# A decoder layer on eight cores: opening in two token halves with roots as columns, one operand sum moved to GpSimd, conditioning sums moved into the key turning

## The diff under test

The first half of x's tokens is loaded and squared ahead of the conditioning weights, the second behind four of them. The squares are no longer added on VectorE: TensorE takes them as the stationary side and one column of the mean matrix as the moving side, so that the mean squares of 86 tokens stand in 86 partitions, six columns a half. The root and the inverse are taken on these columns, written into diagonal matrices and spread over the partitions by six more products; each block of x is then scaled with the result read from PSUM. The third and fourth conditioning pairs each come one up product later, the operators 3 to 5 are loaded ahead of the first raw block, and T1's low part is made earlier. GpSimd makes the sum T3 = B22 - B12, and VectorE makes the low part of B22 that GpSimd made before. In heads 1 to 3 the conditioning sum `wq` comes before turn_keys, `wu` in its middle and (heads 1 and 2) `kT` before the score arguments. The load of the block that takes the place freed by a score product waits for the last turned keys too.

```diff
-LO_AT = (1, 2, 3, 4, 5, 6, 7, 8)
+LO_AT = (1, 2, 3, 4, 6, 7, 8, 9)
 H_AT = {key: n + 1 for n, key in enumerate(H_ORDER)}
-LO_COUNT = {"B11": 4, "B21": 8, "T1": 9, "T2": 10, "T3": 11, "T4": 12}
-T_MADE = {"T1": 1, "T3": 2, "T2": 3, "T4": 4}
+LO_COUNT = {"B11": 4, "T1": 5, "B21": 9, "T2": 10, "T3": 11, "T4": 12, "B22": 13}
+NC, CT = 6, TH // 6
+T_MADE = {"T1": 1, "T2": 2, "T4": 3}
+T_USED = {"T1": 1, "T3": 2, "T2": 3, "T4": 3}
...
-    for n in range(NU):
-        add(("mean", 0, n), n)
-    for r in range(4):
-        add(("ada", 2 * r), 4)
-        add(("ada", 2 * r + 1), 5)
-        add(("adaT", 2 * r), 6)
-        add(("adaT", 2 * r + 1), 7)
-        if r in (1, 2):
-            add(("up", *UPS[r - 1]))
-    for t, (i, b) in enumerate(UPS[2:]):
+    def token_roots(half):
+        add(("mean", 0, half), 4 * half)
+        add(("rr", half), 4 * half, 4 * half + 1)
+
+    def ada_pair(r):
+        for g in (2 * r, 2 * r + 1):
+            add(("ada", g), 6)
+        for g in (2 * r, 2 * r + 1):
+            add(("adaT", g), 7)
+
+    token_roots(0)
+    ada_pair(0)
+    ada_pair(1)
+    add(("up", *UPS[0]))
+    token_roots(1)
+    add(("up", *UPS[1]))
+    ada_pair(2)
+    add(("up", *UPS[2]))
+    ada_pair(3)
+    for t, (i, b) in enumerate(UPS[3:]):
...
-        sq0 = [ar.put(f"x_squares{s}", [P, T], at=x_place["B22"] + 4 * T * s) for s in range(3)]
-        rr0 = ar.put("rr0", [P, T], at=x_place["B22"] + 12 * T)
+        sq0 = ar.put("x_squares", [P, KT, TH], at=x_place["B22"])
+        diag = ar.put("root_diag", [P, 2, NC, CT], at=x_place["T1"])
+        rcol = ar.put("root_cols", [P, 2, NC], at=x_place["T1"] + 8 * TH)
...
+            if kind == "score":
+                sp.wait_ge(*keys_turned(H - 1))
...
-                for k in range(KT):
-                    sp.dma_start(x0[:, k, :], I["xT"][k]).then_inc(x_in[k].sem, 16)
+                def x_load(half):
+                    c = slice(TH * half, TH * half + TH)
+                    for k in range(KT):
+                        if half:
+                            sp.wait_ge(*x_squared(k + 1))
+                        sp.dma_start(x0[:, k, c], I["xT"][k][:, c]).then_inc(x_in[k].sem, 16)
+
+                x_load(0)
                 for g in range(4):
                     ada_load(sp, g)
                 for q in range(2):
                     early_load(q)
+                x_load(1)
                 for g in range(4, 6):
                     ada_load(sp, g)
                 early_load(2)
                 for g in range(6, LEAD_G):
                     ada_load(sp, g)
-                early_load(3)
+                for q in range(3, EARLY):
+                    early_load(q)
                 raw_load(0)
-                for q in range(4, EARLY):
-                    early_load(q)
                 raw_load(1)
...
-                pool.wait_ge(*x_hi_done(HI_COUNT["B22"]))
-                pool.tensor_tensor(x_lo["B22"][:, :, :], x_part("B22"), x_hi["B22"][:, :, :].bitcast(F32), ALU.subtract).then_inc(*x_pool.up())
+                pool.wait_ge(*h_made(2 * KT))
+                pool.wait_ge(*done("ada", LEAD_G - 1))
+                pool.tensor_tensor(x_raw["T3"][:, :, :], x_part("B22"), x_part("B12"), ALU.subtract).then_inc(*x_pool.up())
...
-                for k in range(KT):
-                    act.wait_ge(*x_in[k](16))
-                    if k >= 3:
-                        act.wait_ge(*x_sq_added(k - 2))
-
-                    act.activation(sq0[k and 1 + k % 2][:, :], x0[:, k, :], ACT.Square).then_inc(*squared.up())
-                for n, (t0, w) in enumerate(UNITS):
-                    act.wait_ge(*done("mean", 0, n))
-                    act.activation(rr0[:, t0:t0 + w], ps[:, n, 0:w], ACT.Sqrt, bias=eps_col[:, 0:1]).then_inc(*rms_done.up())
+
+                def x_squares(half):
+
+                    if half:
+                        act.wait_ge(*done("mean", 0, 0))
+                    for k in range(KT):
+                        act.wait_ge(*x_in[k](16 * half + 16))
+                        act.activation(sq0[:, k, :], x0[:, k, TH * half:TH * half + TH], ACT.Square).then_inc(*(squared if half else x_squared).up())
+
+                def token_root(half):
+                    act.wait_ge(*done("mean", 0, half))
+                    act.activation(rcol[0:CT, half, :], ps[0:CT, 4 * half, 0:NC], ACT.Sqrt, bias=eps_col[0:CT, 0:1]).then_inc(*rms_done.up())
+
+                x_squares(0)
+                token_root(0)
...
-                ada_copy(act, 4)
-                ada_copy(act, 5)
+                x_squares(1)
+                token_root(1)
                 for k in range(4):
                     shifted(k, 1)
                 s_copy(0)
+                ada_copy(act, 4)
+                ada_copy(act, 5)
                 shifted(4, 0)
                 shifted(5, 0)
                 op_high(2)
+                x_high("T1")
+                s_copy(1)
+                shifted(4, 1)
+                shifted(5, 1)
                 ada_copy(act, 6)
                 ada_copy(act, 7)
-                shifted(4, 1)
-                shifted(5, 1)
-                s_copy(1)
-                op_high(3)
                 for half in range(2):
                     shifted(6, half)
                     shifted(7, half)
-                x_high("T1")
+                op_high(3)
                 op_high(4)
...
-                for k in range(1, KT):
-                    dve.wait_ge(*squared(k + 1))
-                    if k > 1:
-                        dve.wait_ge(*x_sq_added.now())
-                    dve.tensor_tensor(sq0[0][:, :], sq0[0][:, :], sq0[1 + k % 2][:, :], ALU.add).then_inc(*x_sq_added.up())
-                for n, (t0, w) in enumerate(UNITS):
-                    dve.wait_ge(*rms_done(n + 1))
-                    dve.reciprocal(rr0[:, t0:t0 + w], rr0[:, t0:t0 + w]).then_inc(*rr_done.up())
-
-                def scaled(k):
+                def root_diags(half):
+
+                    dve.wait_ge(*rms_done(half + 1))
+                    link(dve, dve.reciprocal(rcol[0:CT, half, :], rcol[0:CT, half, :]), rr_done)
+                    dve.scalar_tensor_tensor(out=diag[0:CT, half, :, :], in0=bc(ident[0:CT, 0:CT], 1, NC), scalar=float(D),
+                                             in1=bc(rcol[0:CT, half, :], 2, CT), op0=ALU.mult, op1=ALU.mult).then_inc(*rr_done.up())
+
+                def scaled(k, half):
+
                     if k == 0:
-                        dve.wait_ge(*rr_done(NU))
-                    dve.tensor_tensor(x0[:, k, :], x0[:, k, :], rr0[:, :], ALU.mult).then_inc(*t0_done.up())
+                        dve.wait_ge(*done("rr", half))
+                    xs = x0[:, k, TH * half:TH * half + TH].rearrange("p (a n) -> p a n", a=2)
+                    dve.tensor_tensor(xs, xs, ps[:, 4 * half:4 * half + 2, 0:U], ALU.mult).then_inc(*t0_done.up())
...
+                root_diags(0)
+                for k in range(4):
+                    scaled(k, 0)
                 pair_factors(0)
-                for k in range(3):
-                    scaled(k)
+                for k in range(4, KT):
+                    scaled(k, 0)
                 x_low_k("B11", 0)
-                scaled(3)
                 x_low_k("B11", 1)
                 pair_factors(1)
                 op_low(dve, 0)
                 for k in (2, 3):
                     x_low_k("B11", k)
                 op_low(dve, 1)
-                scaled(4)
-                scaled(5)
+                root_diags(1)
+                for k in range(KT):
+                    scaled(k, 1)
                 pair_factors(2)
-                scaled(6)
-                scaled(7)
                 dve.wait_ge(*h_made(H_AT[3, 1]))
                 t_raw("T1", x_part("B12"), x_part("B11"), ALU.subtract)
                 op_low(dve, 2)
+                x_low("T1")
                 pair_factors(3)
                 for k in (4, 5):
                     x_low_k("B21", k)
                     part_sum(kind, 0)
                 for k in (6, 7):
                     x_low_k("B21", k)
-                dve.wait_ge(*h_made(2 * KT))
-                dve.wait_ge(*done("ada", LEAD_G - 1))
-                t_raw("T3", x_part("B22"), x_part("B12"), ALU.subtract)
                 op_low(dve, 4)
-                dve.wait_ge(*t_made(2))
+                dve.wait_ge(*x_pool(5))
                 t_raw("T2", x_raw["T3"][:, :, :], x_part("B11"), ALU.add)
                 op_low(dve, 5)
-                x_low("T1")
                 op_low(dve, 6)
-                dve.wait_ge(*t_made(3))
+                dve.wait_ge(*t_made(2))
                 t_raw("T4", x_raw["T2"][:, :, :], x_part("B21"), ALU.subtract)
                 x_low("T2")
...
                         x_low("T4")
                         op_low(dve, 9)
+                        x_low("B22")
...
                     for a in range(4):
+                        if a == 2:
+                            mid_turn("wu", h)
                         for b in range(4):
...
```

(88 more changed lines are left out.)

## The computation

```python
# one layer; D_MODEL 1024, D_FF 2816, 1024 prompt positions and 8 x 8 sample positions
cs = silu(c)
ada = (cs @ w_ada + b_ada)                      # 9 shift / scale / gate vectors a sequence
h = modulate(rmsnorm(x, g_ffn1), sh1, sc1)      # (x * rsqrt(mean(x*x) + eps) * g) * (1 + sc1) + sh1
x = x + 0.5 * gt1 * ((silu(a) * b) @ w_ffn1_out)   # a, b = split(h @ w_ffn1_in)
h = modulate(rmsnorm(x, g_mix), sh2, sc2)
z = h @ w_in                                    # u, v, q, k, v_m, o, gates, g_a, g_b
qk = silu(causal_conv(z[q and k]))              # then mLSTM, 4 heads, chunks of 128
x = x + gt2 * ((sigmoid(g_a) * y_gmlp + sigmoid(g_b) * y_mlstm) @ w_out)
x = x + 0.5 * gt3 * swiglu(modulate(rmsnorm(x, g_ffn2), sh3, sc3))
y = modulate(rmsnorm(x, g_final), shf, scf)
```

## Where the time went without the edit

| | |
|---|---|
| median of 3 runs | 1260.94 us |
| the profiled execution's own time | 1265.83 us |
| its span, slowest core (core 1) | 1264.1 us |
| spans of the cores | 1251.7 to 1264.1 us |
| TensorE busy | 1199.6 us (95%) |
| VectorE busy | 915.3 us (72%) |
| TensorE busy, 60 to 80 us / 80 to 100 us | 14.09 / 16.19 us |
| VectorE busy, 60 to 80 us / 80 to 100 us | 19.67 / 16.59 us |
| granted clock, 80 to 100 us / 1000 to 1020 us | 0.81 / 0.81 |
| TensorE busy, 140 to 600 us | 457.68 of 460 us |

### Profiler output for the unedited kernel

One profiled execution on the slowest core, in us unless ns is written; L12 is line 12 of the kernel. 1 busy time (PEld: TensorE's weight loads), 2 busy tenths in 40 slices (PEclk: granted clock), 3 DMA queues, 4 the chain that ended last, 5 costly groups with the idle time before them and its releaser, 6 DMA issues.

```text
span 1264.1 us, 23530 instructions; the slowest of 8 cores (1251.7 to 1264.1 us)
## 1 busy us (share of the span) xinstructions
PE 1199.6 (95%) x9717; PEld 1169.7 (93%) x9717; DVE 915.3 (72%) x1641; ACT 420.8 (33%) x728; POOL 55.9 (4%) x51
## 2 busy tenths in 40 slices
PE   2779999999999999999999999999999989999997
PEld 1679999999999999999999999989989879999997
DVE  4787899999999998858999799856854756550003
ACT  4752222232222222334345354442331232220001
POOL 0110000000000000000012032030000000000000
PEclk9889999999999999999999999999999989999999
DMA  8817466764767566898763632734554555599950
GB/s 271 250 34 193 136 166 162 189 145 166 176 147 190 143 164 142 248 297 253 215 184 94 185 134 68 247 122 167 143 213 127 169 184 119 201 333 303 309 186 19
DMA packets 67146, 227.38 MB, mean 180 GB/s; under 512 B 8408, under 2 KB 9560, under 8 KB 54368
## 3 DMA queue, kind: packets, MB, share of 16 engines
q1 hardware_dynamic: 67040, 225.88, 61.3%
HBM read 202.76 MB, written 23.09 MB: 179 GB/s over the span
## 4 chain that ended last, share of the span: by engine, by line
PE 81%; DMA 8%; DVE 7%; SPq 3%; issue 1%; ACT 1%; DVEq 0%; ACTq 0%
PE ps L2374 19%; PE ps L2375 19%; PE ps L2376 19%; PE ps L2391 14%; PE ps L2707 3%; DMA dw_raw<-in_down_stream 3%; DMA op_raw<-in_up_stream 2%; PE ps L2601 1%; SPq L857 1%; DMA g_ops<-g_t 1%; DMA mid_raw<-in_ada_tiles 1%; DMA r<-in_down_stream 1%; DVE x_lo_T L1689 1%; PE ps L2533 1%; DVE dw_lo L1837 1%
## 5 line engine op out<-in xcount | busy, mean ns | idle before, releaser
L2374 PE MATMUL ps<-x_hi_T,op_hi 128*128 128x258 f32 x704 | 200.9, 285 | 7.1 <-DVE op_lo L892 6.2
L2375 PE MATMUL ps<-x_lo_T,op_hi 128*128 128x258 f32 x704 | 201.0, 286 | 0.0
L2376 PE MATMUL ps<-x_hi_T,op_lo 128*128 128x258 f32 x704 | 199.4, 283 | 0.0
L2374 PE MATMUL ps<-dg_hi,dw_hi 128*128 128x258 f32 x616 | 176.2, 286 | 5.7 <-DVE dg_lo L1839 4.4
L2375 PE MATMUL ps<-dg_lo,dw_hi 128*128 128x258 f32 x616 | 175.0, 284 | 0.0
L2376 PE MATMUL ps<-dg_hi,dw_lo 128*128 128x258 f32 x616 | 175.0, 284 | 0.0
L2374 PE MATMUL ps<-x_hi_B,op_hi 128*128 128x258 f32 x528 | 151.7, 287 | 7.0 <-issue 2.2
L2375 PE MATMUL ps<-x_lo_B,op_hi 128*128 128x258 f32 x528 | 150.8, 286 | 0.0
L2376 PE MATMUL ps<-x_hi_B,op_lo 128*128 128x258 f32 x528 | 150.5, 285 | 0.0
L2374 PEld LDWEIGHTS ps<-x_hi_T,op_hi 128*128 128x128 f32 x704 | 134.7, 191 | 7.9 <-issue 6.5
L2376 PEld LDWEIGHTS ps<-x_hi_T,op_lo 128*128 128x128 f32 x704 | 134.4, 191 | 0.0
(11 more groups left out here) (303 smaller groups left out, 2570.6 us busy)
## 6 DMA issues: line engine op xcount, KB each, us to landing
w_one<-in_w_stream SPq DMA_DIRECT2D x61, 1024.0 KB, 20.6
tile_raw<-in_ada_tiles SPq DMA_DIRECT2D x56, 512.0 KB, 4.9
up_raw<-in_up_stream SPq DMA_DIRECT2D x22, 1024.0 KB, 7.9
dg_raw<-g_ops SPq DMA_DIRECT2D x77, 258.0 KB, 3.8
mid_raw<-in_ada_tiles SPq DMA_DIRECT2D x32, 512.0 KB, 4.0
dw_raw<-in_down_stream SPq DMA_DIRECT2D x44, 256.0 KB, 4.6
g_ops<-hid SPq DMA_DIRECT2D x33, 258.0 KB, 3.7
g_ops<-g_t SPq DMA_DIRECT2D x33, 258.0 KB, 7.9
```

The source lines that it names most:

```text
L2374: pe.matmul(out, sh, mh, start=(first and j == 0), stop=False, skip_group_check=more)
L2375: pe.matmul(out, sh, ml, start=False, stop=False, skip_group_check=more)
L2376: ins = pe.matmul(out, sl, mh, start=False, stop=(last and j == end), skip_group_check=more)
```

## Forecast, written ahead of the run

The prediction took the opening (late conditioning weights, then VectorE) and one stall in the heads as what matters, TensorE being nearly always busy between. Gains of 3 + 4 + 1 + 6.6 + 1.4 = 16 us gave 1245 us, range 1235 to 1255.

## Timing with the edit

New time over old: 1.0138, so slower.

The changed kernel takes 1276.22 us (median of 4 runs, 1275.01 to 1280.07); the kernel before took 1260.44 us in the same comparison. The ratio is 1.0138, with a 95% interval of 1.0113 to 1.0163: slower by 1.4%, where 16 us faster was forecast.

The account below looks back on a forecast made before the run.

Parts of the forecast that it names:

- What bounds the opening: First 140 us: an earlier first product gains little before all conditioning weights land; from about 58.9 us VectorE is the limit.
- The sum of the prediction: Whole kernel: 3 + 4 + 1 + 6.6 + 1.4 = 16 us saved, from 1260.9 to 1245 us.
- contrary case: Opening and heads: means products and half-row loads delay 10 us, sums hold keys some 5 us a head: 1270 us; slower, chance 0.03.
- First B21 product 3 us earlier: Opening, near 58.9 us: operator 3 loaded ahead of a raw block, fourth conditioning pair after product (1, 2), gains 3 us.
- Relief of VectorE, 4 us of TensorE's wait for low parts and 1 us of clock: Opening after the first B21 product: less VectorE work cuts 4 us of TensorE's 8.0 us op_lo wait, plus 1 us clock.
- The stall in the heads, 8 us: Heads, 1,009 to 1,016 us: earlier conditioning sums remove TensorE's 6.6 us wait for c_pr and some 1.4 us of clock.

## Looking back

### Why the prediction was wrong

The kernel became 16 us slower (1276.2 us for 1260.4), where 16 us faster was forecast. The main cause is the opening: on the median core the down stage starts 25.9 us later than before. The largest part of it that the runs isolated is the way in which the mean squares are made. TensorE multiplies all eight blocks of squares by a single column, 96 instructions for each half of the tokens, for 14.21 and 11.02 us, and the conditioning pairs and up products that stand behind them in its order wait. With the squares added on VectorE again these stretches took 1.89 and 1.92 us and the down stage started 10.4 us earlier; with the second half's products issued twice, for 14.6 us more, it started 13.6 us later.

The traces say where the 25.9 us went. Until the down stage TensorE is not idle for longer than before but for less time, 31.6 us in place of 40.8. It is busy for longer: 22.0 us more with the means, 5.7 us with spreading the roots over the partitions, 4.5 us more with the same conditioning pairs and 3.7 us more with the same up products, both at a lower granted clock (0.96 in the mean up to the down stage, 0.99 before).

**What bounds the opening.** The prediction said that an earlier start is worth little, because the last conditioning weights arrive late, and that VectorE is the limit from 58 us on. That was right of the kernel before and was carried over to the changed one, where it no longer held, because TensorE had been given work there that the sum put at nothing. This is the step that failed. Before, on the slowest core, TensorE took up the fourth conditioning pair at 51.8 us, when its weights had landed, and had turned it at 54.9 us. After, it was turned at 81.9 us (median core), with nothing to load any more: from 60 to 100 us the core moved 1 GB/s, and VectorE, 19.67 us busy of 20 before, was busy for 11.03 us from 60 to 80. The limit had passed from loads and VectorE to the serial chain squares, means, root, diagonal, rows, scaling, shift, run twice and threaded through the instruction orders of TensorE and ScalarE, with most of the added time on TensorE.

**The price of the new products.** The sum of the prediction had no term for the 96 one-column products (192 instructions). They stood only in its contrary case, at 1270 us, which gave the products and the half-row loads together 10 us and the rest to the heads, where nothing was lost. They cost 25.2 us of TensorE in place of 3.6 for the four wide products before. One moving column doesn't make a product cheap: 51 instructions passed in 4.00 us at a granted clock of 0.93, 78 ns each, and 48 in 7.00 us at 0.50, 146 ns each. The Trainium skill, "TensorE: Matmul & The Clock Gate", section "LDWEIGHTS (loading the stationary operand)", has a weight load take as many cycles of 1.2 GHz as it has columns; by that page 86 columns are an estimated 72 ns. The trace agrees at its faster clock, with 78 ns; at the lower clock the measured 146 ns hold. The squares, 86 columns of them each time, are the operand that is loaded, and in the 4.00 us the weight loads were busy for 4.00.

**First B21 product 3 us earlier.** The prediction hoped for this from an earlier load of operator 3 and from the later place of the fourth pair. The product came 32 us later, at 91.05 us in place of about 58.9. Operator 3 did land early (hardly anything was loaded from 60 us on), but its high part had been put behind the second half's shifts on ScalarE and its low part beside GpSimd's T3; TensorE waited 9.25 us for it. With operators 2 and 3 split earlier, however, the down stage gained only 2.2 us and the kernel took 1276.3 us, so the order of these two was a small part.

**Relief of VectorE, 4 us of TensorE's wait for low parts and 1 us of clock.** VectorE was relieved (72.76 us busy in the first 100 us before, 38.06 after), and it bought nothing, because VectorE was waiting. TensorE's wait for low parts grew from 8.0 to 16.3 us, and the granted clock of the first 100 us fell from 0.91 to 0.83. The contention moved as forecast, but its size was passed over: T3 took 4.54 us on GpSimd for 2.29 on VectorE, and the low part beside it 4.62 for 0.69. The Trainium skill, "SBUF — State Buffer", section "SBUF: two separate sides", calls the port pair that VectorE and GpSimd share an exclusive lock; the trace agrees, as the low part ended 0.55 us behind T3 and not at twice its own length. With T3 back on VectorE and B22's low part back on GpSimd the kernel was no faster (1279.2 us). T2 started 2.0 us earlier, but the stretch from T2 to the down stage, where B22's low part on GpSimd (6.43 us) holds up a low part on VectorE (5.05 us in place of 0.68), took 3.6 us longer.

**The stall in the heads, 8 us.** The prediction said that sums which share one buffer hold VectorE up, so that TensorE waits 6.6 us for the copies of the states (c_pr), and that with the sums made earlier this wait goes, and 1.4 us of clock with it. This step held. The kernel before with the heads' part alone took 1254.1 us against 1262.2, and its traces were 6.6 us shorter from the gate products to the last stage: 6 to 8 us. The 6.6 us wait for c_pr is gone from the trace of after, with the clock at 1.00 from 1000 to 1020 us where it had been 0.81. A part was paid back: the later turned keys make TensorE wait, for up to 5.9 us on a core of the kernel with this part alone and up to 2.1 us in the changed kernel.

**What stays open.** With the squares added on VectorE and operators 2 and 3 split earlier, both at once, the kernel took 1265.4 us, and 13.1 us of the 25.9 remain. They are not the fourth pair's place: turned 11.1 us earlier, it moved the down stage by 1.2 us. They are not the second half's place either (0.6 us), nor the two hidden by one another: both moves together were 3.5 us slower. In every order T2 started at 79.4 to 84.1 us for 63.9 before.

The traces give the sum of what remains. TensorE is idle for 39.8 us until the down stage, 1.0 less than before. It is busy for 5.7 us with the roots' rows, for 4.8 us more with the same conditioning pairs and for 3.3 us more with the same up products, at a lower clock (0.97 in the mean for 0.99). This is an account and not a test: no run takes the rows away, or gives the clock back, and the time could then turn into waiting. What all these kernels share is the chain run twice (each half waits 1.3 to 1.4 us for its diagonals and takes 2.86 us for its rows), pairs whose two groups share a bank and so wait for the copy between them, T1's low part moved forward, and T3 on GpSimd beside the last low parts of B21. Which of these keeps the 13 us wasn't separated.

### What to carry to other kernels

When work leaves a busy engine, follow it to where it lands and price it there. Here 13.6 of 14.6 us that were added to TensorE's order reached the next stage, and products whose stationary side is the big operand took 78 to 148 ns an instruction, though only one column moved. A wait that ends on another engine's work says which limit holds in this kernel; after a change that reorders the stage it has to be read again, by walking the new order engine by engine. Adding up an engine's busy and idle time up to a common landmark shows in one table whether a stage is late by waiting or by work. Small moves that undo a stall of one shared buffer, as in the heads, are worth measuring alone, since here a gain of 6 to 8 us was buried in a loss of 26.

### What the runs showed that wasn't expected

- The granted clock fell while TensorE was fully busy: from 46 to 57 us TensorE did nothing but one-column products, and was busy for 10.93 of the 11 us, and the clock went from 0.93 to 0.50; with the products doubled it stayed at 0.50 from 60 to 70 us with TensorE busy for all of it.
- In the first half's products, 8 to 22 us, the record gives a clock of 1.00, yet 96 instructions took 14.21 us, 148 ns each. That is the spacing of the later stretch at 0.50 and not that at 0.93. With the squares on VectorE twelve such instructions took 1.89 us at a recorded 1.00 in the first half and 1.92 us at 0.50 in the second. So the record at the very start of an execution may not show the clock that was granted.
- In the changed kernel VectorE's subtraction of 512 columns beside GpSimd's of 2064 took 4.62 us in place of 0.69, and in the kernel before one of 2064 columns took 5.57 us in place of 2.29: in both cases it ended within one own length of GpSimd's end.
